# Moving seven weight splits on ScalarE from inside the residual and h2 loop to behind it

## The chip, the cores and the metric

One Trainium2 chip, 8 cores, one program on all of them. The time is the device time in microseconds of the slowest core for one execution. Two times differ measurably when they are about 0.5% apart.

## The reference

One layer of a streaming encoder for a prompt of 2048 tokens and 8 streams of 16 new tokens, D_MODEL 1024, D_FF 2816. The part around the change:

```python
x = x + gt1[:, None, :] * rms_norm(merged @ w_out, g_post_mix)
h2 = modulate(rms_norm(x, g_pre_ffn), sh2, sc2)
g_conv, new_ffn = causal_dwconv(h2 @ w_gate, ffn_hist, ffn_conv_w, ffn_conv_b)
f = (jax.nn.gelu(g_conv, approximate=True) * (h2 @ w_up)) @ w_down
x = x + gt2[:, None, :] * rms_norm(f, g_post_ffn)
```

Ahead of it stands token mixing (attention and a conformer convolution), all in float32.

## The kernel before

Each core takes 256 tokens of the prompt, a halo before them, and one stream of 16 tokens; features lie on the 128 partitions, tokens on the columns (274 of them in the part that matters here, 272 at the end). Weights are read by every core in full, in 160 units of 128 x 1024 words, two units to a pair and to a DMA.

Products are made in two halves. A float32 weight unit is split into a high part (`w_hi`, float16) and a low part (`w_lo`, bfloat16, the rest), and so are the activations; a product is three matmuls (hi·hi, hi·lo, lo·hi). The split of a unit runs over three engines:
- SP's queue loads pairs into four places of `raw`; it refills a place when both units of its pair have their low part.
- ScalarE makes `w_hi` (L869, in `high_parts(last)`: it splits every unit up to number `last` that it has not yet done).
- GpSimd makes `w_lo` (L559) for most units, in the order of the units, each as soon as its `w_hi` is there; VectorE makes `w_lo` (L1114, in `vector_lows`) for the others. Of the MLP's units VectorE has `up` 3, 5, 7, ...

The order of units is written out: `gate 0, up 0, gate 1, up 1, ...` and then the 22 units of `down`. All five engines run their program in order; semaphores are counted.

The stage of the change, the residual and h2 loop, has eight passes, one for each 128 features k. In a pass VectorE multiplies the output projection by the RMS row (L1514), adds it to `xres` (L1518, `x1_ready`), and makes the low part of h2 for the pass before (L1507, two instructions: 258 columns of the prompt, 16 of the stream; `h_ready`). ScalarE waits for `x1_ready`, makes the high part of h2 (L1051, L1052; `h_hi`, for which L1507 waits) and the squares of x (L1054), which VectorE adds up (L1477). TensorE multiplies each finished k with the first five gate and up units (L577). When the squares are summed, TensorE adds them over the partitions (L619, `token_sums`), VectorE and ScalarE take the root (L1177, L875 `root("ffn")`, L1187 to L1192), and TensorE spreads it over the partitions (L630, `spread`).

Then the MLP loop over i = 0 to 21. VectorE: `w_lo` of a unit where it is due (L1114), scale the gate tile and free its bank (L1554 to L1556), the low half of f of the step before (L1545), three taps of the convolution (L1563, L1565 twice), the up tile (L1574, L1575), and the product (L1586, two instructions). In i = 0 it also makes the coefficients of the last norm (L1151, L1156, L1166, L1172). ScalarE: the padded gate tile (L1066, L1069 to L1071, `gate_ready`), gelu (L1079), a `w_hi`, the high half of f (L1082), a `w_hi`. TensorE goes ahead of both through a ring of six PSUM banks, so that gate 3 waits until VectorE has read gate 0, and gate 4 until it has read gate 1. The down projection's first tile takes f step by step as it comes, the other seven follow.

Of the kernel before, what the change touches and what calls it, by code (L numbers as in the profile page):

```python
# [93 lines left out]
UNIT = {name: u for u, name in enumerate(STREAM)}  # L94
# [39 lines left out]
def whole_by_vector(u):  # L134

    return low_by_vector(u) and UNIT["out", 5] <= u < UNIT["gate", 0]
# [115 lines left out]
def streaming_layer(nc, consts, x, w, cache_k, cache_v,  # L252
                    y, kp, vp, convp, convs, ffnt, k_old, v_old, k_new, v_new):
    with ExitStack() as ctx:
# [217 lines left out]
        def wait_raw_and_slot(eng, u):  # L472

            n = u // 2
            eng.wait_ge(w_in[n % RAW_PAIRS], 16 * (n // RAW_PAIRS + 1))
            if SLOT_BEFORE[u] is not None:
                wait_used(eng, SLOT_BEFORE[u])
# [17 lines left out]
        def raw_unit(u):  # L495
            return raw[:, u // 2 % RAW_PAIRS, u % 2]
# [4 lines left out]
        def quarters(kind):  # L501
            _, n, width = NORMS[kind]
            return [min(c * width, n - width) for c in range(4)], n, width
# [68 lines left out]
        def _(pe):  # L572
# [18 lines left out]
            def ada_product(u):  # L591

                _, part, k = STREAM[u]
                wait_low(pe, u)
                if part == 0 and k % 2 == 0 and k > 0:

                    pe.wait_ge(mod_ready, k // 2)
                if part == 5 and k == 0:
                    pe.wait_ge(mod_ready, EARLY + 2)
                out = psum[:, BANK[ADA_TILE[u]], LATE_COL:LATE_COL + 4] if u in ADA_TILE else ada_columns(part, k, k + 1)  # L600
                for kt in range(KD):
                    for a in (w_hi, w_lo):
                        ins = pe.matmul(out, a[:, SLOT[u], kt, :], cond4[:, kt, :],  # L603
                                        start=kt == 0 and a is w_hi, stop=kt == KD - 1 and a is w_lo)
                ins.then_inc(ada_mm, 1)
# [254 lines left out]
        def _(act):  # L860
            highs = [0]

            def high_parts(last):

                while highs[0] <= min(last, UNITS - 1):
                    u = highs[0]
                    if not whole_by_vector(u):
                        wait_raw_and_slot(act, u)
                        act.activation(w_hi[:, SLOT[u]], raw_unit(u), ACT.Copy).then_inc(hi_done, 1)  # L869
                    highs[0] += 1  # L870

            def root(kind):
                _, n, width = NORMS[kind]
                act.wait_ge(var_ready, NORMS[kind][0] + 1)
                act.activation(token[0:width, 1, :], token[0:width, 0, :], ACT.Sqrt).then_inc(root_ready, 1)  # L875
# [173 lines left out]
            for k in range(KD):  # L1049
                act.wait_ge(x1_ready, k + 1)  # L1050
                act.activation(h2[:, 0, k, 0:MS], xres[:, k, M0:S0], ACT.Copy, scale=mod[:, 4, k, 0:1])  # L1051
                act.activation(h2[:, 0, k, MS:MC], xres[:, k, S0:XC], ACT.Copy, scale=mod[:, 4, k, 1:2])\  # L1052
                   .then_inc(h_hi, 1)
                act.activation(sq[:, k, :], xres[:, k, M0:XC], ACT.Square).then_inc(x1_sq, 1)  # L1054
                high_parts(UNIT["up", 2] + k)
            root("ffn")
            high_parts(UNIT["gate", 0] + MLP_LEAD)

# [46 lines left out]
        def _(dve):  # L1105
# [19 lines left out]
            def made(t):  # L1125
                dve.wait_ge(mm, t + 1)
                if t in TILE_ADA:
                    u = TILE_ADA[t]
                    _, part, k = STREAM[u]
                    dve.wait_ge(ada_mm, sum(name[0] == "ada" for name in STREAM[:u + 1]))  # L1130
                    dve.tensor_copy(ada_late[:, part - 2, k, :], psum[:, BANK[t], LATE_COL:LATE_COL + 4])
                return psum[:, BANK[t], :]
# [594 lines left out]
```

## Time and profile before

| what | value |
|---|---|
| runs of the kernel before | 490.96 us median of 3 (488.67 to 491.11) |
| profiled execution, its time | 489.17 us |
| its longest span (core 6) | 487.4 us; the eight cores 473.8 to 487.4 us |
| PE, PEld busy | 406.3 us (83%), 323.3 us (66%) |
| DVE, ACT, POOL busy | 346.4 us (71%), 267.0 us (55%), 248.7 us (51%) |
| DMA | 88.23 MB, mean 181 GB/s |
| chain that ended last | PE 47%, DVE 32%, ACT 9%, issue 6%, DMA 4% |

PE is TensorE (matmuls), PEld its weight loads, DVE VectorE, ACT ScalarE, POOL GpSimd, SP the engine that issues most DMAs. Matmuls overlap, so busy time of PE says little of how full it is; gaps between instructions say more. The granted clock is the share of TensorE's full clock that the chip allowed: 1.00 is 2.4 GHz and 0.50 is 1.2 GHz.

### The profile page before, as it was taken

Reading aid. Unit: us, or ns where it says so; the run is one execution under the profiler, and the core shown is the slowest. Engines: PE = TensorE matmul, PEld = TensorE weight load, DVE = VectorE, ACT = ScalarE, POOL = GpSimd, SP = SyncE. Lnnn points to the kernel's source line nnn. Section 1 sums busy time; section 2 is a strip of 40 time slices with the busy share of each in tenths; the row PEclk is TensorE's granted clock in tenths of the full one; section 3 lists DMA queues with packets and bytes.
Section 4 is the critical chain, followed back from the end, with each engine's and each line's share of the span. In section 5 each row is a group of like instructions: output and inputs, shape, how many; then the busy total and the mean of one; then the engine's idle time right before and its main releaser. Section 6 shows DMA issues by size and latency. Waiting matters only on the chain.

```text
span 487.4 us, 9560 instructions; the slowest of 8 cores (473.8 to 487.4 us)
## 1 busy us (share of the span) xinstructions
PE 406.3 (83%) x3773; PEld 323.3 (66%) x3773; DVE 346.4 (71%) x743; ACT 267.0 (55%) x561; POOL 248.7 (51%) x119
## 2 busy tenths in 40 slices
PE   5346398899979969969934769999999997999993
PEld 5234276477757857757834557888888886888773
DVE  2799957867898995884987968867787887222305
ACT  3656539657655644934535635776777677432010
POOL 1356747998672891463457533566566533331001
PEclk9999789999998997997975989999999999998885
DMA  7986783778650881754666106556445654045002
GB/s 226 338 244 237 235 280 99 276 232 274 225 180 21 270 286 50 225 208 173 249 198 258 75 1 210 225 210 221 173 175 173 231 201 174 1 174 121 1 1 91
DMA packets 15197, 88.23 MB, mean 181 GB/s; under 512 B 3216, under 2 KB 4496, under 8 KB 4912
## 3 DMA queue, kind: packets, MB, share of 16 engines
q1 hardware_dynamic: 15008, 87.47, 52.5%
q8 instruction: 30, 0.49, 0.4%
q14 instruction: 15, 0.12, 0.1%
q10 hardware_dynamic: 144, 0.14, 0.1%
HBM read 86.14 MB, written 1.54 MB: 180 GB/s over the span
## 4 chain that ended last, share of the span: by engine, by line
PE 47%; DVE 32%; ACT 9%; issue 6%; DMA 4%; SPq 0%; DVEq 0%; ACTq 0%
PE banks L577 41%; DVE w_lo L1114 7%; DVE banks L1308 4%; ACT w_hi L869 3%; DMA xres<-in_x 3%; DVE banks L1565 3%; DVE h_words L1272 2%; DVE h_words L1507 2%; PE banks L603 2%; DVE banks L1563 2%; DMA raw<-in_w 1%; ACT conv_words L1069 1%; DVE banks L1586 1%; PE banks L704 1%; PE banks L630 1%
## 5 line engine op out<-in xcount | busy, mean ns | idle before, releaser
L559 POOL TENSOR_TENSOR w_lo<-raw,w_hi 128x1024 bf16<-128x1024 f32 x108 | 245.5, 2292 | 197.4 <-ACT w_hi L869 197.3
L577 PE MATMUL banks<-h_words,w_hi 128*128 128x276 f16 (+3 forms) x1184 | 226.8, 294 | 23.3 <-DVE h_words L1272 10.1
L869 ACT ACTIVATE w_hi<-raw 128x1024 f16<-128x1024 f32 x153 | 156.0, 1051 | 43.4 <-DMA raw<-in_w 43.3
L577 PE MATMUL banks<-h_words,w_lo 128*128 128x276 f16 (+3 forms) x592 | 173.7, 293 | 0.0
L577 PEld LDWEIGHTS banks<-h_words,w_hi 128*128 128x128 f16 x1184 | 116.8, 101 | 59.0 <-DVE h_words L1272 11.1
L1114 DVE TENSOR_TENSOR w_lo<-raw,w_hi 128x1024 bf16<-128x1024 f32 x52 | 80.6, 1563 | 8.0 <-ACT w_hi L869 7.7
L577 PEld LDWEIGHTS banks<-h_words,w_lo 128*128 128x128 bf16 x592 | 59.6, 101 | 16.2
L577 PE MATMUL banks<-shared,w_hi 128*128 128x272 f16 x352 | 67.8, 297 | 2.8 <-DVE shared L1545 2.8
L1308 DVE SCALAR_TENSOR_TENSOR banks<-glu,cst,banks 128x304 f32<-128x304 f32 x116 | 53.3, 532 | 0.0
L577 PE MATMUL banks<-shared,w_lo 128*128 128x272 f16 x176 | 52.3, 297 | 0.0
L577 PEld LDWEIGHTS banks<-shared,w_hi 128*128 128x128 f16 x352 | 36.4, 104 | 11.8 <-DVE shared L1545 3.1
L603 PE MATMUL banks<-cond,w_hi 128*128 128x4 f16 x384 | 24.0, 166 | 11.9 <-DVE mod L1156 8.3
L603 PEld LDWEIGHTS banks<-cond,w_hi 128*128 128x128 f16 x384 | 23.0, 100 | 13.5 <-issue 8.8
L577 PE MATMUL banks<-merged_words,w_hi 128*128 128x274 f16 x128 | 25.5, 301 | 4.7 <-DVE merged_words L1453 4.7
L1477 DVE TENSOR_TENSOR banks<-banks,gated 128x274 f32<-128x274 f32 (+1 forms) x15 | 6.6, 442 | 29.9 <-ACT gated L1092 29.9
L1563 DVE TENSOR_SCALAR banks<-conv_words,cst 128x274 f32<-128x274 f32 x22 | 12.4, 566 | 20.0 <-ACT conv_words L1071 20.0
L1079 ACT ACTIVATE conv_words<-banks 128x274 f32<-128x274 f32 x22 | 8.8, 399 | 31.3 <-DVE banks L1565 31.3
L603 PE MATMUL banks<-cond,w_lo 128*128 128x4 f16 x384 | 23.7, 165 | 0.0
L1565 DVE SCALAR_TENSOR_TENSOR banks<-conv_words,cst,banks 128x274 f32<-128x274 f32 x44 | 22.3, 507 | 1.6
L577 PE MATMUL banks<-att,w_hi 128*128 128x274 f16 x128 | 22.9, 280 | 0.5 <-DVE att L1437 0.4
L603 PEld LDWEIGHTS banks<-cond,w_lo 128*128 128x128 bf16 x384 | 21.6, 99 | 0.7
L577 PEld LDWEIGHTS banks<-shared,w_lo 128*128 128x128 bf16 x176 | 18.2, 104 | 4.4
(175 smaller groups left out, 488.1 us busy)
## 6 DMA issues: line engine op xcount, KB each, us to landing
raw<-in_w SPq DMA_DIRECT2D x80, 1024.0 KB, 6.2
xres<-in_x SPq DMA_DIRECT2D x2, 800.0 KB, 12.2
out_y<-xres SPq DMA_DIRECT2D x3, 272.0 KB, 2.2
cst<-in_consts SPq DMA_DIRECT2D x1, 485.0 KB, 4.9
out_y<-xres ACTq DMA_DIRECT2D x1, 136.0 KB, 2.0
out_y<-xres SPq DMA_DIRECT2D x1, 136.0 KB, 2.2
bias_s<-merged_words SPq DMA_DIRECT2D x8, 5.0 KB, 5.7
out_kp<-kk SPq DMA_DIRECT2D x1, 64.0 KB, 6.6
```

The source lines that it names most:

```text
L559: nc.gpsimd.tensor_tensor(w_lo[:, SLOT[u]], raw_unit(u), w_hi[:, SLOT[u]], ALU.subtract)\
L577: ins = pe.matmul(out, a[:, SLOT[u], wk, :], moving[:, xpart, k0 + n, cols], start=start and n == part == 0, stop=stop and n == len(tiles) ...
L603: ins = pe.matmul(out, a[:, SLOT[u], kt, :], cond4[:, kt, :], start=kt == 0 and a is w_hi, stop=kt == KD - 1 and a is w_lo)
L869: act.activation(w_hi[:, SLOT[u]], raw_unit(u), ACT.Copy).then_inc(hi_done, 1)
L1079: act.activation(gelu, gconv, ACT.Gelu_apprx_tanh).then_inc(gelu_ready, 1)
L1114: dve.tensor_tensor(w_lo[:, SLOT[u]], raw_unit(u), w_hi[:, SLOT[u]], ALU.subtract).then_inc(lo_vector, 1)
L1272: dve.scalar_tensor_tensor(out=h[:, 1, k, 0:S0], in0=hx[:, k, 0:S0], scalar=mod[:, 0, k, 0:1], in1=h[:, 0, k, 0:S0], op0=ALU.add, op1=ALU. ...
L1308: ins = dve.scalar_tensor_tensor(out=acc_c if j < TAPS - 1 else dw[:, c, :], in0=src, scalar=tap, in1=acc_c, op0=ALU.mult, op1=ALU.add)
L1477: ins = dve.tensor_tensor(acc[:, 0:n] if k == KD - 1 else total, sq[:, 0, 0:n] if k == 1 else total, sq[:, k, 0:n], ALU.add)
L1507: ins = dve.scalar_tensor_tensor(out=h2[:, 1, k, c], in0=xres[:, k, src], scalar=mod[:, 4, k, stream:stream + 1], in1=h2[:, 0, k, c], op0= ...
L1563: own.link(dve.tensor_scalar(gconv, src, tap, fconv_b[:, i:i + 1], ALU.mult, ALU.add))
L1565: ins = dve.scalar_tensor_tensor(out=gconv, in0=src, scalar=tap, in1=gconv, op0=ALU.mult, op1=ALU.add)
```

## The change

```diff
@@ -1052,7 +1052,6 @@
                 act.activation(h2[:, 0, k, MS:MC], xres[:, k, S0:XC], ACT.Copy, scale=mod[:, 4, k, 1:2])\
                    .then_inc(h_hi, 1)
                 act.activation(sq[:, k, :], xres[:, k, M0:XC], ACT.Square).then_inc(x1_sq, 1)
-                high_parts(UNIT["up", 2] + k)
             root("ffn")
             high_parts(UNIT["gate", 0] + MLP_LEAD)
```

The call in pass k split one unit (none in pass 0, since `up 2` is split ahead of the loop). Without it the call that already stands behind `root("ffn")`, with MLP_LEAD = 12, finds the units from `gate 3` to `gate 6` still to do. The order of instructions on the other engines is unchanged; line numbers behind the removed one are lower by one.

ScalarE's instructions before, from the first pass of the loop (the split inside passes 1 and 2):

```order
L1051 ACTIVATE h_words<-xres,mod 128x258
L1052 ACTIVATE h_words<-xres,mod 128x16
L1054 ACTIVATE gated<-xres 128x274
L869 ACTIVATE w_hi<-raw 128x1024
L1051 ACTIVATE h_words<-xres,mod 128x258
L1052 ACTIVATE h_words<-xres,mod 128x16
L1054 ACTIVATE gated<-xres 128x274
L869 ACTIVATE w_hi<-raw 128x1024
```

Passes 3 to 7 read the same; the last split stands right ahead of the root (L875). ScalarE's instructions in the changed kernel, from the last pass of the loop to the first step of the MLP:

```order
L1051 ACTIVATE h_words<-xres,mod 128x258
L1052 ACTIVATE h_words<-xres,mod 128x16
L1054 ACTIVATE gated<-xres 128x274
L875 ACTIVATE token<-token 69x4
L869 ACTIVATE w_hi<-raw 128x1024 x7
L1065 ACTIVATE conv_words<-cst 128x2
L1068 ACTIVATE conv_words<-conv_words,gate_shift 128x256
L1069 ACTIVATE conv_words<-conv_words,gate_shift 128x16
L1070 ACTIVATE conv_words<-conv_words,gate_shift 128x2
```

Seven splits (gate 3, up 3, gate 4, up 4, gate 5, up 5, gate 6) have moved from behind passes 1 to 7 to between the root and the first gate tile.

## Rows read from the trace of the kernel before

The rows in order of time read: start in us from the span's start, duration in us, engine, line, instruction, output<-inputs, shapes, how many in a row (x), and in brackets the idle time before it with what ended it.

**Rows 1.** Each core: span in us, mean granted TensorE clock (share of full).
```profile
core 2: 485.0 us, clock 0.887
...
core 6: 487.4 us, clock 0.918
```

**Rows 2.** Stages of core 6: busy us (instructions), then granted clock, DMA share, GB/s.
```profile
304.60:410.70 106.10, 106.10 (x902) 87.87 (x903) 84.20 (x229) 74.66 (x179) 61.79 (x27) 1.00 0.55 198
410.70:413.80 3.10, 0.30 (x4) 0.01 (x1) 2.35 (x7) 2.17 (x4) 0.28 (x1) 0.91 0.58 246
```

**Rows 3.** VectorE in order of time, the MLP: start, us, idle before.
```profile
404.51 0.57 DVE L1563 TENSOR_SCALAR banks<-conv_words,cst 128x274 f32<-128x274 f32 x1 [0.61 <-ACT conv_words L1071]
```

**Rows 4.** TensorE in order of time, in the h2 loop.
```profile
278.33 0.41 PE L577 MATMUL banks<-h_words,w_hi 128*128 128x276 f16 x2 [2.97 <-DVE h_words L1507]
...
285.99 0.66 PE L619 MATMUL banks<-ones,acc 128*69 128x1 f32 x8 [3.96 <-DVE acc L1477]
```

**Rows 5.** VectorE in order of time, in the h2 loop.
```profile
268.09 0.43 DVE L1518 TENSOR_TENSOR xres<-banks,xres 128x274 f32<-128x274 f32 x1
...
272.54 0.63 DVE L1507 SCALAR_TENSOR_TENSOR h_words<-xres,mod,h_words 128x258 f16<-128x258 f32 x2
...
274.40 3.87 DVE L1507 SCALAR_TENSOR_TENSOR h_words<-xres,mod,h_words 128x258 f16<-128x258 f32 x2 [0.18 <-ACT h_words L1052]
...
281.27 2.00 DVE L1507 SCALAR_TENSOR_TENSOR h_words<-xres,mod,h_words 128x258 f16<-128x258 f32 x2 [0.18 <-ACT h_words L1052]
283.19 0.43 DVE L1518 TENSOR_TENSOR xres<-banks,xres 128x274 f32<-128x274 f32 x1
```

**Rows 6.** GpSimd in order of time, in the h2 loop.
```profile
273.85 4.39 POOL L559 TENSOR_TENSOR w_lo<-raw,w_hi 128x1024 bf16<-128x1024 f32 x2 [2.87 <-ACT w_hi L869]
280.71 2.13 POOL L559 TENSOR_TENSOR w_lo<-raw,w_hi 128x1024 bf16<-128x1024 f32 x1 [2.47 <-ACT w_hi L869]
```

**Rows 7.** ScalarE in order of time, from the loop to the first MLP step.
```profile
256.71 3.88 ACT L869 ACTIVATE w_hi<-raw 128x1024 f16<-128x1024 f32 x4
...
283.65 0.51 ACT L1051 ACTIVATE h_words<-xres,mod 128x258 f16<-128x258 f32 x1 [1.15 <-DVE xres L1518]
...
286.88 0.20 ACT L875 ACTIVATE token<-token 69x4 f32<-69x4 f32 x1 [1.25 <-DVE token L1177]
...
293.38 0.51 ACT L1069 ACTIVATE conv_words<-conv_words,gate_shift 128x256 f32<-128x256 f32 x1 [6.20 <-DVE gate_shift L1556]
```

**Rows 8.** Stages of core 6, columns as in rows 2.
```profile
249.40:269.90 20.50, 9.87 (x160) 8.56 (x161) 15.53 (x30) 8.29 (x18) 11.94 (x6) 0.50 0.64 236
...
287.00:290.40 3.40, 3.40 (x18) 2.61 (x16) 1.53 (x6) 0.18 (x2) 0.82 (x1) 0.50 0.00 0
```

**Rows 9.** VectorE in order of time, first MLP step.
```profile
291.57 1.23 DVE L1114 TENSOR_TENSOR w_lo<-raw,w_hi 128x1024 bf16<-128x1024 f32 x1
...
296.98 0.18 DVE L1166 SCALAR_TENSOR_TENSOR mod<-mod,cst 128x16 f32<-128x16 f32 x1
...
297.26 2.50 DVE L1586 SCALAR_TENSOR_TENSOR banks<-conv_words,up_shift 128x256 f32<-128x256 f32 x2
```

**Rows 10.** GpSimd in order of time, first MLP step.
```profile
297.41 2.31 POOL L559 TENSOR_TENSOR w_lo<-raw,w_hi 128x1024 bf16<-128x1024 f32 x1 [9.59 <-ACT w_hi L869]
```

**Rows 11.** VectorE in order of time, early in the kernel.
```profile
36.31 1.48 DVE L1166 SCALAR_TENSOR_TENSOR mod<-mod,cst 128x4 f32<-128x4 f32 x1
```

**Rows 12.** GpSimd in order of time, early in the kernel.
```profile
33.26 4.52 POOL L559 TENSOR_TENSOR w_lo<-raw,w_hi 128x1024 bf16<-128x1024 f32 x2 [5.16 <-ACT w_hi L869]
```

**Rows 13.** TensorE in order of time, the first product of gate 4.
```profile
301.58 0.40 PE L577 MATMUL banks<-h_words,w_hi 128*128 128x276 f16 x2 [0.39 <-DVE gate_shift L1556]
```

**Rows 14.** Stages of core 6 in the down projection, columns as in rows 2.
```profile
413.30:416.70 3.40, 2.91 (x13) 1.90 (x14) 0.44 (x1) 3.37 (x7) 2.12 (x1) 0.50 0.00 0
...
443.50:475.00 31.50, 30.95 (x223) 23.91 (x220) 6.75 (x9) 5.99 (x16) 2.13 (x1) 0.81 0.14 31
```

**Rows 15.** The same columns for core 2.
```profile
400.00:422.00 22.00, 19.16 (x153) 15.31 (x151) 14.36 (x37) 16.92 (x38) 8.51 (x4) 0.92 0.39 144
```

## The prediction

> **What bounds the kernel now.** I read the page's head, then the cores, then the stages around the edit, then each engine's instructions in order of time there. The profiled execution has its longest span, 487.4 us, on core 6 [rows 1] and a time of 489.17 us, so 1.8 us lie around the span; it is 1.8 us under the median of the runs, 490.96 us, which is what I subtract from. TensorE is by far the busiest engine. It is still not what sets the pace in the two places that matter.
>
> The MLP stretch from 304.6 to 410.7 us shows TensorE full [rows 2], but then it has almost nothing to do for 3.1 us [rows 2]: it has consumed everything that VectorE and ScalarE had finished and waits for the last low half of f. In that stretch VectorE waits 0.6 us in a pass for ScalarE's gate_ready, not for TensorE [rows 3]; this row stands for the passes from i = 3 to 21 (1.4 us in every other one up to i = 16). So from the end of the h2 loop on, the chain VectorE–ScalarE sets when the down projection can run its last products, and TensorE has about 3 us in hand.
>
> In the residual and h2 loop (k = 0 to 7, 260 to 285 us) the clock of the stage is VectorE's passes: TensorE has holes of 2.97 and 3.96 us, ended by VectorE [rows 4].
>
> **What the edit removes.** In the loop VectorE's two L1507 instructions (low part of h2, 258 and 16 columns, both inputs in SBUF) take 0.63 us together in the pass at 272.54, but 3.87 at 274.40 and 2.00 at 281.27 [rows 5]; the pass at 269.40 reads like the one at 281.27. GpSimd's splits lie exactly there: two back to back from 273.85, one from 280.71 [rows 6], one more at 268.85. An instruction of VectorE that reads SBUF twice and meets a running GpSimd split stands until that split ends (281.27 + 2.00 = 283.27 against 280.71 + 2.13 = 282.84, plus the instruction and its pair). GpSimd's splits are released one after another by ScalarE's w_hi, which the edit takes out of the loop. So these three passes drop to 0.63: (2.00 − 0.63) twice + (3.87 − 0.63) = 5.98 us.
>
> A second, small part: L1518 of pass 2 starts at 268.09 and of pass 7 at 283.19 [rows 5], 15.10 us for five passes; less 5.98 leaves 9.12, or 1.82 a pass. The bare chain of a pass is L1518 0.43, ScalarE's L1051 and L1052 0.74 (from 283.65 [rows 7] to VectorE's next L1507 at 284.39), and L1507 0.63, less 0.05 where L1507 and the next L1518 overlap: about 1.75. The difference, 0.37 us in all, is ScalarE still in a split when xres is ready. It goes too. **Term 1: −6.35 us.** The split work before the loop (four w_hi at 256.71 [rows 7]) and the 4 us that it costs in pass 0 stay as they are.
>
> Can TensorE follow? It needs 15 matmuls per k, 0.117 us each at the full clock, so 1.76 us a pass against 1.75. Until 269.9 it is granted half the clock [rows 8], so its first 15, from 266.5, put it 1.7 us back. It ends k = 5 about 278.8 us, and the squares are now ready at 285.99 − 6.35 = 279.6. It just fits; on a core that gets its clock later the root may slip by up to 0.5 us. Nothing taken off for it.
>
> **What the edit adds behind the loop.** I count from the end of ScalarE's root, 286.88 + 0.20 = 287.1 [rows 7], as zero; in the changed kernel zero is at 280.7. The words of the change say eight units; the order shows seven, and behind the root, so the root is not held up. Seven w_hi at 0.95 us (3.88 for four) end at +0.95, +1.9, ... +6.6. Five of these units are GpSimd's, two VectorE's (up 3, up 5).
>
> ScalarE: its L1069 of i = 0 began at +6.3 (293.38 [rows 7]); now it comes after the seventh split, +6.65. **Lateness 0.34 us**, which i = 0's L1563 inherits.
>
> GpSimd: it starts at +1.03 and then runs five splits of 2.13 us back to back, and i = 0's up 6 (w_hi about +10.6) as the sixth. Five of VectorE's instructions in i = 0 and at the head of i = 1 read SBUF twice: L1114 (up 3), L1166, two L1586, and L1114 (up 5). Before, GpSimd rested from 287.8 to 297.4 and only the second L1586 was caught: the pair took 2.50 us [rows 9] beside the split at 297.41 [rows 10]. Now:
> - L1114 of up 3 began at +4.5 (291.57 [rows 9]). TensorE's k = 6 products and half of spread ran at half clock before, 287.0 to 290.4 [rows 8], behind the 3.96 us hole; that hole is gone, so spread comes about 1.4 us sooner and L1114 arrives at +3.0. It meets the first split until +3.15 and ends +4.25; GpSimd's second split is held by 1.05 meanwhile. All this is hidden, since ScalarE is not free before +6.65.
> - GpSimd's splits then end at +6.3, +8.4, +10.5, +12.6, +15.0.
> - L1166 (mod from mod and cst, 128x16) was at +9.9 [rows 9], now +10.24, and waits to +10.5. That such a tiny one is caught is shown early in the kernel: 1.48 us at 36.31 [rows 11] beside GpSimd's pair of splits from 33.26 to 37.78 [rows 12], against 0.18 here.
> - The first L1586 comes at +10.7, just inside the fifth split, and gets in at +12.6; the second meets the sixth, and ends at **+15.0**. Before, the pair ended at +12.66. L1114 of up 5 follows at once, uncaught, as before.
> So **term 2: +2.36 us** on VectorE's chain from i = 0 to i = 1. It is not sensitive to where exactly each instruction lands: whichever of them slips past, the next in line meets the same sixth split, and GpSimd's backlog ends at +15.
>
> From i = 1 on every distance is as before. The low halves of gate 3, gate 4, up 4 are ready at +3, +6, +8, TensorE wants them at +7, +13, +20. SP's refills of raw wait for both lows of a pair; the first is free at +4.3 (was +5.7), the next at +8.4 (was at once), and ScalarE wants these words at +15 and later, 6 us being the time of a load. So the queue of SP hides its shift.
>
> TensorE: gate 4 needs gate 1's bank, which VectorE frees 2.36 us later; TensorE stands there about 4.2 us instead of 0.4 [rows 13], and may then run a few us at half clock (after the 3.96 us hole it did), a loss of up to 1.7 us. It has 3.1 us in hand at 410.7. So this costs nothing, but eats half of what it has.
>
> **Term 3: the clock at the down projection.** After the 3.1 us hole core 6 is granted 0.50 from 413.3 to 416.7 [rows 14]: 15 matmuls at 0.23 instead of 0.117, 1.65 us, and this is on the path. Core 2 shows the same, 0.92 over 400 to 422 us [rows 15] where the six besides it and core 6 are at 1.00. These are the two cores with the longest spans [rows 1]. With the hole shrunk to about 1.5 us the drop is likely gone. It acts on two of eight cores in this execution, but the time is that of the slowest; I take half of it: −0.8 us.
>
> **The skill's rule that weighs here.** Rows show waits only for instructions with two SBUF inputs. The Trainium skill, Advanced Engine Details and Errata, VectorE Performance Modes, says that a single-input copy with source and destination in SBUF can also use the second port, shared with GpSimd. No row shows the tiny copy L1172 beside a running split. By that rule L1172 would be caught by the fifth split and both L1586 by the sixth, i = 0 would end at +15.3, and the sum would be 0.3 us less gain.
>
> **Sum.** −6.35 + 2.36 − 0.8 = −4.8 us; 490.96 − 4.8 = **486.2 us**. Without the last term it is 487.0.
>
> **Rivals.**
> 1. *The backlog does not bite* (the L1586 pair slips past, or GpSimd's later splits are spread out): only ScalarE's 0.34 remains. −6.35 + 0.34 − 0.8 = −6.8, 484.2 us. For it: L1166 misses the gap by only 0.3 us. Against: six splits in a row have no gap.
> 2. *The gain is mostly given back*: TensorE falls further back than its 3.1 us, say by half clock twice and a late supply, or the backlog catches a further pair in i = 1 (another 2.1 us). −6.35 + 2.36 + 2.1 = −1.9, 489.1 us; with both, no change. For it: TensorE's stop at gate 4 is ten times longer. Against: its work from gate 4 to the down projection is fixed, and i = 1's GpSimd split ends before L1586.
> 3. *Slower*: the third clock level. Core 6 is granted 0.81 from 443.5 to 475 us [rows 14], in the down projection that TensorE bounds; each us there costs 0.19. The same work packed denser could bring that level earlier. It decides once it lasts some 25 us longer (4.8 / 0.19) on the slowest core; over the whole down projection, 61 us, it would be 30 us more, a price of 5.7, 491.9 us. Against: the stretch made denser is short and lies 150 us earlier.
> 4. *The edit does nothing*: excluded by the order, in which ScalarE's w_hi do leave the loop.
>
> **Chances.** Forecast 0.64 (484.9 to 487.8 by itself: term 3 whole or none, term 2 by 0.8 either way), rival 1 0.14, rival 2 0.16, rival 3 with all else that ends slower 0.06. Within 0.5% (2.5 us, about what can be told from no change) lies most of rival 2 and a little of the forecast. Faster: 0.64 × 0.95 + 0.14 + a little of rival 2, 0.76. Same 0.18, slower 0.06. The range takes in rival 1 and rival 2: 483.8 to 489.5.
>
> **What the changed profile would show.** Each L1507 pair from pass 1 on at 0.63 us and L1518 of passes 2 to 7 within 8.8 us; no GpSimd split from 266 us to the root; six in a row behind it; the L1586 pair of i = 0 at about 4.3 us; TensorE standing 4 us ahead of gate 4, and 1 to 2 us instead of 3 ahead of the last products of f. The forecast is wrong if the low parts stay slow without GpSimd beside them, if VectorE's passes from i = 1 on are longer than 5.4 us, or if TensorE has no hole left before the down projection.

## The result, and the profile after

| | median | lowest to highest | runs |
|---|---|---|---|
| before | 490.14 us | 488.67 to 491.11 | 4 |
| changed | 484.32 us | 484.0 to 486.07 | 4 |

The changed kernel takes 0.9887 of the time before, 95% interval 0.9839 to 0.9934: 5.8 us less, where 4.8 were predicted. (The 486.2 us of the prediction were counted from 490.96 us; with a fourth run the median before is 490.14.) Stages are compared below on cores that were granted the same clock there, because a granted clock of 0.81 of full falls in different stages from run to run and moves the time by more than the edit does.

The cores with the longest spans in the changed kernel, in columns as in [rows 1]; the profile is that of core 3:

```profile
core 2: 481.6 us, clock 0.884
core 3: 482.2 us, clock 0.881
...
core 6: 481.1 us, clock 0.893
```

The mean of all eight spans fell from 481.6 to 477.6 us, by 4.0 us.

VectorE in the residual and h2 loop, in order of time, the answer to [rows 5] (L1506, L1517 and L1585 are the former L1507, L1518 and L1586):

```profile
266.32 4.07 DVE L1506 SCALAR_TENSOR_TENSOR h_words<-xres,mod,h_words 128x258 f16<-128x258 f32 x2
270.31 0.43 DVE L1517 TENSOR_TENSOR xres<-banks,xres 128x274 f32<-128x274 f32 x1
...
275.04 0.63 DVE L1506 SCALAR_TENSOR_TENSOR h_words<-xres,mod,h_words 128x258 f16<-128x258 f32 x2
...
280.88 0.44 DVE L1517 TENSOR_TENSOR xres<-banks,xres 128x274 f32<-128x274 f32 x1
```

GpSimd from the loop to the second MLP step, the answer to [rows 6] and [rows 10]:

```profile
261.81 8.55 POOL L559 TENSOR_TENSOR w_lo<-raw,w_hi 128x1024 bf16<-128x1024 f32 x4 [4.17 <-ACT w_hi L869]
285.81 13.73 POOL L559 TENSOR_TENSOR w_lo<-raw,w_hi 128x1024 bf16<-128x1024 f32 x6 [15.45 <-ACT w_hi L869]
```

Pass 0 still pays 4.07 us beside the last of four earlier splits, which end at 270.36. From there to the root GpSimd rests, each L1506 pair takes 0.63 us, and the L1517 of passes 2 and 7 (272.07, in a row not shown, and 280.88) lie 8.8 us apart instead of 15.1.

Behind the root it is the other way round. ScalarE in order of time, then VectorE from the end of the first step's convolution, the answers to [rows 7] and [rows 9]:

```profile
284.58 0.21 ACT L875 ACTIVATE token<-token 69x4 f32<-69x4 f32 x1 [2.20 <-DVE token L1176]
284.69 6.72 ACT L869 ACTIVATE w_hi<-raw 128x1024 f16<-128x1024 f32 x7
...
291.41 0.49 ACT L1068 ACTIVATE conv_words<-conv_words,gate_shift 128x256 f32<-128x256 f32 x1
```

```profile
287.73 1.30 DVE L1113 TENSOR_TENSOR w_lo<-raw,w_hi 128x1024 bf16<-128x1024 f32 x1
...
292.32 0.57 DVE L1562 TENSOR_SCALAR banks<-conv_words,cst 128x274 f32<-128x274 f32 x1 [2.75 <-ACT conv_words L1070]
...
295.00 0.23 DVE L1165 SCALAR_TENSOR_TENSOR mod<-mod,cst 128x16 f32<-128x16 f32 x1
295.26 0.15 DVE L1171 COPY coefs_done<-ones 128x1 f32<-128x1 f32 x1
295.33 4.25 DVE L1585 SCALAR_TENSOR_TENSOR banks<-conv_words,up_shift 128x256 f32<-128x256 f32 x2
```

The L1585 pair enters beside GpSimd's fifth split and leaves at 299.58, with the sixth (285.81 + 13.73 = 299.54): 4.25 us where it took 2.50. In the next step TensorE shows what that costs it. The first row answers to [rows 13]. In the second TensorE takes the last low half of f, for which it waited 2.8 us before:

```profile
301.40 0.62 PE L577 MATMUL banks<-h_words,w_hi 128*128 128x276 f16 x2 [3.88 <-DVE gate_shift L1555]
...
413.65 0.40 PE L577 MATMUL banks<-shared,w_hi 128*128 128x272 f16 x2 [0.44 <-DVE shared L1544]
```

And by stages, columns as in [rows 2]:

```profile
299.80:306.60 6.80, 5.20 (x23) 3.43 (x24) 5.40 (x16) 5.12 (x13) 2.18 (x2) 0.51 0.58 166
306.60:413.50 106.90, 106.61 (x906) 87.98 (x903) 84.90 (x229) 74.51 (x179) 62.02 (x27) 1.00 0.58 196
413.50:470.00 56.50, 54.21 (x465) 45.34 (x465) 12.45 (x14) 17.13 (x34) 10.65 (x5) 1.00 0.29 66
```

After the stop of 3.88 us TensorE runs 6.8 us at half its clock (1.2 GHz). It then holds the full clock through the end of the MLP into the down projection: the half clock of [rows 14] at that place is gone, on all eight cores.

Something else stands there now on the three slowest cores, 2, 3 and 6. TensorE waits 1.7 to 1.9 us in the middle of the down projection for a low part, which is late because ScalarE waited for the load of the weights (8.6 us here, 6.8 us on core 1, where TensorE does not wait). Core 3, TensorE and ScalarE:

```profile
450.13 0.41 PE L577 MATMUL banks<-shared,w_hi 128*128 128x272 f16 x2 [1.91 <-DVE w_lo L1113]
...
445.73 2.00 ACT L869 ACTIVATE w_hi<-raw 128x1024 f16<-128x1024 f32 x2 [8.56 <-DMA raw<-in_w]
```

Before, cores 1 and 5 had such a wait, of 0.6 and 1.4 us, and the slowest had none.

I cut each core's span at the same five instructions: the first L1517 (pass 0), the reciprocal of the root, the gate scale L1553 of i = 1, the last low half of f, the end. In us:

| stage | before, cores 0, 1, 3, 4 | before, cores 2, 6 | before, cores 5, 7 | changed, all cores |
|---|---|---|---|---|
| pass 0 to root | 26.7 | 26.7 | 27.0, 27.1 | 20.4 to 20.5 |
| root to gate scale of i = 1 | 12.5 | 13.7 | 13.5, 13.3 | 15.8 |
| to the last low half of f | 112.5 to 112.6 | 112.5 | 112.6 | 112.5 to 112.6 |
| sum | 151.7 to 151.9 | 152.9 to 153.0 | 153.0 | 148.8 |

So the stages around the edit are worth 2.9 to 4.2 us, by core. The rest of the 5.8 us lies outside them.

### The profile page after: what moved, and what is told of

It reads as the page before. It is cut to its first block, busy times and chain, and to the rows that moved or that the text cites. A ratio compares the mean times of both kernels' runs of the same rounds, so it can differ in the third digit from the quotient of the medians.

```text
span 482.2 us, 9560 instructions; the slowest of 8 cores (472.7 to 482.2 us)
## 1 busy us (share of the span) xinstructions
PE 417.6 (87%) x3773; PEld 328.4 (68%) x3773; DVE 342.6 (71%) x743; ACT 267.8 (56%) x561; POOL 250.1 (52%) x119
## 4 chain that ended last, share of the span: by engine, by line
PE 35%; DVE 33%; ACT 13%; DMA 11%; issue 5%; POOL 1%; SPq 0%; DVEq 0%; ACTq 0%
PE banks L577 28%; DVE w_lo L1113 9%; DMA raw<-in_w 8%; ACT w_hi L869 6%; DVE banks L1564 5%; DMA xres<-in_x 3%; DVE banks L1562 3%; ACT conv_words L1068 2%; DVE h_words L1271 2%; DVE banks L1585 2%; PE banks L603 2%; PE banks L704 2%; POOL w_lo L559 1%; DVE conv_words L1553 1%; ACT conv_words L1069 1%
## 5 line engine op out<-in xcount | busy, mean ns | idle before, releaser
L577 PE MATMUL banks<-h_words,w_hi 128*128 128x276 f16 (+3 forms) x1184 | 238.9, 304 | 22.3 <-DVE h_words L1271 8.6
L577 PE MATMUL banks<-h_words,w_lo 128*128 128x276 f16 (+3 forms) x592 | 179.7, 304 | 0.0
L577 PEld LDWEIGHTS banks<-h_words,w_hi 128*128 128x128 f16 x1184 | 120.3, 104 | 62.5 <-DVE h_words L1271 9.8
L1113 DVE TENSOR_TENSOR w_lo<-raw,w_hi 128x1024 bf16<-128x1024 f32 x52 | 75.4, 1463 | 9.5 <-ACT w_hi L869 9.2
L577 PEld LDWEIGHTS banks<-h_words,w_lo 128*128 128x128 bf16 x592 | 61.5, 104 | 18.6
L577 PE MATMUL banks<-shared,w_hi 128*128 128x272 f16 x352 | 61.3, 279 | 2.3 <-DVE w_lo L1113 1.9
L577 PE MATMUL banks<-shared,w_lo 128*128 128x272 f16 x176 | 49.1, 279 | 0.0
L577 PEld LDWEIGHTS banks<-shared,w_hi 128*128 128x128 f16 x352 | 34.3, 98 | 9.2 <-DVE w_lo L1113 2.2
L1562 DVE TENSOR_SCALAR banks<-conv_words,cst 128x274 f32<-128x274 f32 x22 | 12.5, 566 | 21.8 <-ACT conv_words L1070 21.8
L577 PE MATMUL banks<-att,w_hi 128*128 128x274 f16 x128 | 27.1, 314 | 0.0
L1585 DVE SCALAR_TENSOR_TENSOR banks<-conv_words,up_shift 128x256 f32<-128x256 f32 (+1 forms) x44 | 19.0, 478 | 2.4
```

The source lines that it names most:

```text
L577: ins = pe.matmul(out, a[:, SLOT[u], wk, :], moving[:, xpart, k0 + n, cols], start=start and n == part == 0, stop=stop and n == len(tiles) ...
L1113: dve.tensor_tensor(w_lo[:, SLOT[u]], raw_unit(u), w_hi[:, SLOT[u]], ALU.subtract).then_inc(lo_vector, 1)
L1562: own.link(dve.tensor_scalar(gconv, src, tap, fconv_b[:, i:i + 1], ALU.mult, ALU.add))
L1585: ins = dve.scalar_tensor_tensor(out=prod[:, cols], in0=up_scaled[:, cols], scalar=up_shift[:, stream:stream + 1], in1=gelu[:, act_cols], ...
```

## Experiments

The runs below were made on three other chips. There the 0.81 clock often falls inside the MLP on some cores; the MLP takes some 120 us and more on them instead of 112.5, and times are both higher and wider. So the time decides little, and the stages on cores at the full clock decide: where nothing was changed they mostly repeat within 0.1 us. Each edit is shown against the changed kernel unless another is named.

**Only GpSimd's share of the edit.** The kernel before, ScalarE's splits left in the loop, but GpSimd's low parts from gate 3 on wait for the root:

```diff
+                    if u == UNIT["gate", 3]:
+                        pool.wait_ge(root_ready, NORMS["ffn"][0] + 1)
```

> The kernel before, with ScalarE's seven w_hi left inside the loop; only GpSimd is held back: it waits for the root of the loop's norm before it makes the low part of gate 3. Port theory (VectorE's L1507 waits for GpSimd's running split): the L1507 pairs of passes 1 to 7 fall to 0.63 us each, and pass 0 to root, 26.7 us before and 20.5 in the changed kernel, becomes 20.8 (5.98 us less, ScalarE's 0.3 to 0.4 us of delay stays). Rival (ScalarE's splits are what slows the loop): it stays at 26.7 us. The backlog of GpSimd starts at the root, some 1 us sooner than in the changed kernel, and ScalarE is free, so root to gate 1 becomes about 15 us (13.7 before on core 6, 15.8 changed). In time 3 to 5 us less than before.

Core 3, VectorE and ScalarE in two passes of the loop, then VectorE and GpSimd behind the root (lines are one or two higher here; L1508 is the low part of h2, L870 w_hi, L1189 a step of the root, L1115 the low part of up 3):

```profile
264.78 0.64 DVE L1508 SCALAR_TENSOR_TENSOR h_words<-xres,mod,h_words 128x258 f16<-128x258 f32 x2 [0.30 <-ACT h_words L1053]
...
266.65 0.64 DVE L1508 SCALAR_TENSOR_TENSOR h_words<-xres,mod,h_words 128x258 f16<-128x258 f32 x2 [0.17 <-ACT h_words L1053]
...
264.98 1.04 ACT L870 ACTIVATE w_hi<-raw 128x1024 f16<-128x1024 f32 x1
266.85 1.04 ACT L870 ACTIVATE w_hi<-raw 128x1024 f16<-128x1024 f32 x1
...
277.05 1.98 DVE L1189 TENSOR_TENSOR banks<-token 69x4 f32<-69x4 f32 x1
...
281.57 2.69 DVE L1115 TENSOR_TENSOR w_lo<-raw,w_hi 128x1024 bf16<-128x1024 f32 x1
...
276.89 11.45 POOL L560 TENSOR_TENSOR w_lo<-raw,w_hi 128x1024 bf16<-128x1024 f32 x5 [15.13 <-ACT token L876]
```

With all of ScalarE's splits still in the loop, each L1508 pair takes 0.64 us, and the stage takes 21.08 us: 5.65 less than before. The last 0.63 us (to 20.45) is ScalarE: a pass is 1.87 us here and 1.76 in the changed kernel. So nine tenths of what the loop gains come from the GpSimd splits that the edit drags out of it, and not from the time of ScalarE's own. The five splits were then all ready at the root and caught L1189, a step of the root itself, and L1115: the next stage took 15.43 us. The time, 502.13 us (490.57 to 502.48) against 497.56 (485.12 to 502.36) for the kernel before on that chip, says nothing: two cores had the 0.81 clock throughout the MLP (125 us to the last low half of f instead of 112.5).

**Only the changed kernel's backlog.** The changed kernel, with GpSimd's last two of the six splits put behind the product of i = 0:

```diff
+                    if u == UNIT["gate", 6]:
+                        pool.wait_ge(prod_ready, 1)
```

> The changed kernel, with GpSimd waiting for the first product of the MLP (prod_ready 1) before the low part of gate 6, so that four splits instead of six follow the root in a row. Backlog theory: the L1586 pair of i = 0 meets no split after the fourth, and falls from 4.25 us to 0.6 to 1.0; root to gate 1 falls from 15.8 to about 12.2 us, some 3.5 us less time than the changed kernel. Rival (ScalarE's seven splits ahead of its gate tile are what costs): the pair stays long or the wait moves to ScalarE, root to gate 1 stays above 15 us. If TensorE and the supply of weights bound the MLP after all, root to gate 1 falls but the time does not.

Core 3, the product (now L1586) of i = 0 and i = 1, then GpSimd:

```profile
287.64 0.63 DVE L1586 SCALAR_TENSOR_TENSOR banks<-conv_words,up_shift 128x256 f32<-128x256 f32 x2
...
293.08 2.71 DVE L1586 SCALAR_TENSOR_TENSOR banks<-conv_words,up_shift 128x256 f32<-128x256 f32 x2
...
278.13 9.38 POOL L560 TENSOR_TENSOR w_lo<-raw,w_hi 128x1024 bf16<-128x1024 f32 x4 [15.45 <-ACT w_hi L870]
288.35 7.40 POOL L560 TENSOR_TENSOR w_lo<-raw,w_hi 128x1024 bf16<-128x1024 f32 x3 [0.84 <-DVE banks L1586]
```

The pair of i = 0 is free, root to gate scale is 12.2 us instead of 15.8, and TensorE stands 0.26 us at gate 4 instead of 3.88. But three splits in a row now reach to 295.75 and catch the pair of i = 1, and the MLP takes 114.5 us instead of 112.5. The sum from pass 0 is 147.2 us, 1.6 less than the changed kernel, where I expected some 3.5. The time was 491.47 us (488.68 to 508.15) beside 493.2 (478.51 to 494.11) for the changed kernel on the same chip. The changed kernel's repeat:

> The changed kernel itself, to have it in the same rounds as the other three: 0.987 to 0.992 of before.

Its median was 0.991 of the 497.56 us of the kernel before on that chip; the fastest run of each was 478.51 against 485.12 us.

**The same end by a shorter lead.** MLP_LEAD from 12 to 10: ScalarE has five splits to do behind the root, not seven.

```diff
-MLP_LEAD = 12
+MLP_LEAD = 10
```

> The changed kernel with MLP_LEAD 10 instead of 12: five w_hi behind the root instead of seven, and two units less ahead all through the MLP. Backlog theory: GpSimd has four splits in a row, done 10.5 us behind the root; ScalarE reaches its gate tile about 1.6 us sooner; the L1586 pair of i = 0 ends about 11 us behind the root instead of 15: root to gate 1 about 12 us instead of 15.8, time 3.5 to 4 us less than the changed kernel, 1.8 to 2% less than before. Rival (the lead is needed: the MLP's supply runs dry with two units less): passes from i = 1 on get longer than 5.4 us and the time is that of before or more.

Core 3, VectorE behind the root, then TensorE ahead of the last products of f:

```profile
285.23 2.02 DVE L1165 SCALAR_TENSOR_TENSOR mod<-mod,cst 128x16 f32<-128x16 f32 x1
287.28 0.15 DVE L1171 COPY coefs_done<-ones 128x1 f32<-128x1 f32 x1
287.35 0.63 DVE L1585 SCALAR_TENSOR_TENSOR banks<-conv_words,up_shift 128x256 f32<-128x256 f32 x2
...
405.34 0.64 PE L577 MATMUL banks<-shared,w_hi 128*128 128x272 f16 x2 [3.76 <-DVE shared L1544]
```

The lateness of ScalarE is gone (the first tap comes at +5.7 us from the root instead of +7.5), but L1165 arrives beside the fourth split and waits 2.02 us, so the next gate scale is at 12.2 us all the same. Every second MLP step, and towards the end every one, then waits for ScalarE's w_hi: the MLP takes 115.8 us instead of 112.5. The sum is 148.5, nearly the changed kernel's 148.8; the time was 489.57 us (488.87 to 492.04). What the shorter backlog gives the shorter lead takes again.

**Ahead of the root instead of behind it.**

```diff
-            root("ffn")
             high_parts(UNIT["gate", 0] + MLP_LEAD)
+            root("ffn")
```

> The changed kernel with the seven w_hi ahead of the root of the loop's norm instead of behind it. If what the edit gains hangs on their place behind the root: ScalarE's root comes 3.5 to 4 us later, pass 0 to root (VectorE's reciprocal) 24 to 24.5 us instead of 20.45; GpSimd's backlog ends as early as before, so root to gate 1 falls from 15.8 to about 12.5 us; together about the same or 0.5 us worse. If the place does not matter: pass 0 to root stays 20.45 us.

Core 6, ScalarE and VectorE at the root:

```profile
281.07 6.72 ACT L869 ACTIVATE w_hi<-raw 128x1024 f16<-128x1024 f32 x7
...
287.92 0.17 DVE L1186 RECIPROCAL token<-token 69x4 f32<-69x4 f32 x1 [4.59 <-ACT token L875]
```

The root waits 4.3 us longer than it must; root to gate scale is then 13.8 us, since GpSimd's backlog is over before the product, which meets one split as before. The sum is 151.1, 2.3 us worse than the changed kernel and hardly better than before, where I expected at most 0.5 worse than the changed kernel. (Three runs, 507.91 us in the median; the profiled one took 504.82 us, with the 0.81 clock in the MLP on cores 0 to 3.)

**Both holds.** The changed kernel with gate 6 behind the product of i = 0 and gate 7 behind that of i = 1:

```diff
+                    if u == UNIT["gate", 6]:
+                        pool.wait_ge(prod_ready, 1)
+                    if u == UNIT["gate", 7]:
+                        pool.wait_ge(prod_ready, 2)
```

> The changed kernel with GpSimd's splits let through in two portions: gate 6 waits for the first product of the MLP, gate 7 for the second. Backlog theory: as in hold_two_splits the first L1586 pair is free (root to gate 1 12.2 us), and i = 1's pair, which there met the third of three splits in a row (the step took 6.38 us instead of 4.31), now meets at most the end of the second; the MLP from gate 1 on takes 113 to 113.5 us instead of 114.5, and the sum is 2.7 us under the changed kernel's on a core at full clock, 3 us at most in time. If the 2 us that hold_two_splits gave back had another cause (the supply of weights), it stays at 114.5.

GpSimd on core 3, and TensorE ahead of the last products of f:

```profile
278.23 9.38 POOL L562 TENSOR_TENSOR w_lo<-raw,w_hi 128x1024 bf16<-128x1024 f32 x4 [15.47 <-ACT w_hi L872]
288.46 5.12 POOL L562 TENSOR_TENSOR w_lo<-raw,w_hi 128x1024 bf16<-128x1024 f32 x2 [0.85 <-DVE banks L1588]
...
402.54 0.41 PE L580 MATMUL banks<-shared,w_hi 128*128 128x272 f16 x2 [2.92 <-DVE shared L1547]
```

All of the backlog's cost comes back: 20.45, 12.2, and 112.6 us, in sum 145.3, 3.5 under the changed kernel, where I expected 2.7. TensorE has its 2.9 us in hand again. 490.75 us (489.87 to 493.65) against 497.62 (485.86 to 517.17) for the kernel before. The changed kernel ran beside them:

> The changed kernel in the same rounds: 0.987 to 0.992 of before; 2.5 us more than hold_spread, 3.5 to 4 us more than early_four_held.

It took 497.84 us (491.44 to 507.27), no gain in the median, where I expected some 1%. That median says little. It falls between four runs of 491.4 to 493.9 us and four of 501.8 to 507.3; of the eleven of the kernel before one took 485.9, six 496.0 to 498.3 and four 506.9 to 517.2. In each of the eight at least two cores had a mean clock under 0.90, so this neither shows a gain nor refutes one. In the profiled run cores 0 to 3 (471.8 to 475.6 us) show the stages of the first profile to 0.1 us; on cores 4 to 7 (489.4 to 490.9) TensorE has a low clock, core 5:

```profile
226.00:388.00 162.00, 149.70 (x1218) 116.47 (x1216) 122.22 (x281) 96.28 (x226) 89.59 (x39) 0.78 0.51 176
```

With it the MLP takes 120 to 121 us. Of the 3.5 us that both holds give at the full clock, 1.1 to 3 are left there (sums of 156.2 and 156.5 us against 157.6 to 159.2). No profile has the kernel before with this clock in the MLP, so what the edit itself is worth there is not shown.

**Pass 0's 4 us too.** The four splits ahead of the loop cost pass 0 its 4 us. Making them before the first root instead, while TensorE multiplies the output projection:

```diff
-            high_parts(UNIT["out", KD - 1] + LEAD)
+            high_parts(UNIT["up", 2])
             root("post")
```

> The changed kernel, and the four splits that stood between the root of the output norm and the loop (gate 1 to up 2) moved ahead of that root, where ScalarE stands idle for 7 us. Port theory: GpSimd's four low parts end about when pass 0 begins, so L1522 falls from 1.3 to 0.2 us and the L1507 pair of pass 0 from 4.07 to 0.63; pass 0 to root falls from 20.45 to 16 us, or to 17 where TensorE, which starts at half clock, is now the later one. Ahead of it L1166 and L1188 of the output norm meet GpSimd and give back 1.5 to 2 us: 2.5 to 3 us less time than the changed kernel. Rival (pass 0 is long for another reason, the wait for the first h2 columns): it stays near 20 us.

Core 2, VectorE around the root of the norm before the loop, then GpSimd:

```profile
250.22 2.04 DVE L1150 TENSOR_TENSOR ada_sum<-ada_late,cst 128x16 f32<-128x16 f32 x2
252.28 2.07 DVE L1155 TENSOR_TENSOR mod<-ada_late,ada_sum 128x16 f32<-128x16 f32 x2
254.46 1.92 DVE L1165 SCALAR_TENSOR_TENSOR mod<-mod,cst 128x16 f32<-128x16 f32 x1
...
259.19 1.35 DVE L1187 TENSOR_TENSOR banks<-token 69x4 f32<-69x4 f32 x1
...
250.01 10.50 POOL L559 TENSOR_TENSOR w_lo<-raw,w_hi 128x1024 bf16<-128x1024 f32 x5 [1.15 <-ACT w_hi L869]
```

The loop drops to 16.8 to 17.6 us as expected. But from VectorE's second square on the stage before it grows by 4.9 us on four cores and 2.7 on the other four, where I expected 1.5 to 2: the same splits now catch three tiny coefficient steps and a step of the root. 493.03 us (492.24 to 501.79) against 497.62 (483.66 to 500.73) for the kernel before on that chip. Together with the hold of gate 6:

> The kernel of early_four, with GpSimd holding gate 6 and up 6 until the first product of the MLP, as in hold_two_splits. If the two effects are independent: pass 0 to root as in early_four, root to gate 1 12.2 us, MLP from gate 1 on 114.5 us (2 us longer, as the held splits meet i = 1's L1586), 4 to 5 us less time than the changed kernel; the best version so far.

The loop was 16.3 us, root to gate scale 12.2, the MLP 114.5, all as expected, and the stage ahead again 2.6 us longer on one core and 4.8 on seven; 490.21 us (487.42 to 491.88). Over both stretches that is about 1 us less than the changed kernel on seven cores, where I expected 4 to 5. The kernel before, once more on that chip, for the stages:

> The kernel before itself, for its stages on this chip: pass 0 to root 26.7 us, root to gate 1 12.5 to 13.7 us, MLP from gate 1 on 112.5 us where a core has its full clock, and about 120 us on cores that are granted 0.81 through the MLP, if that level has nothing to do with the edit; if the edit's denser TensorE work brings the level, no core of this run has it in the MLP.

Its profiled run, 482.11 us, had no 0.81 clock on any core: loop 26.7 us on seven of eight cores, root to gate scale 12.5 to 14.5, MLP 112.5, down projection 66.7 to 69.4. The other run took 499.15 us, with mean clocks of 0.87 to 0.89 on cores 0 to 3, though the kernel is the same. I had written that a profile without that clock in the MLP would speak for the edit as what brings it. One quiet execution is not enough for that, with the other run beside it, and whether the edit has a part in it stays open.

**All of it, with GpSimd held where VectorE is on the path.** The early four, both holds, and gate 1's low part behind the sums of the norm before:

```diff
+                    if u == UNIT["gate", 1]:
+                        pool.wait_ge(sums_ready, NORMS["post"][0] + 1)
```

> The kernel of hold_spread, and early_four's four w_hi ahead of the root of the output norm, but with GpSimd waiting for the squares' sum before it begins on them, so that the coefficients (L1150, L1155, L1165) do not meet it. In early_four these took 6 us instead of 0.8 and gave back the whole gain. Now: VectorE's sixth square to pass 0 14.3 us (13.1 changed, 17.8 in early_four), pass 0 to root 17.5 to 18.5 us (20.45 changed, 16.3 in early_four_hold_two): 1 to 1.5 us less than hold_spread. Rival: the pieces of the port's cost only move, and the sum over both stretches stays at 33.5 us as in the changed kernel.

The stage ahead grows by 1.8 us only (one step of the root is caught, core 3 below), the loop takes 16.3 us on every core, and the sum with the stage ahead is 2.4 us less than with the two holds alone, where I expected 1 to 1.5.

```profile
251.67 1.97 DVE L1192 TENSOR_TENSOR banks<-token 69x4 f32<-69x4 f32 x1
```

The time was 487.09 us (476.37 to 488.69) against 497.62 (485.86 to 517.17) for the kernel before: the fastest version, about 2% under it, by the medians and by the fastest run of each. It loses 1.5 us elsewhere: TensorE's 2.95 us without work are back, and seven of eight cores run 3.4 us at half clock behind them (down projection 69 to 70 us, against 67.6 on the one that does not).

## Why the prediction was right, and where it was off

**Term 1, −6.35 us: right, −6.3 on six cores, −6.5 and −6.7 on cores 5 and 7, whose root was later before.** Its split was 5.98 for GpSimd's splits and 0.37 for ScalarE's; the runs give 5.65 and 0.63.

**Term 2, +2.36 us: the mechanism right, the size right for core 6 (+2.1) and too small for four others (+3.3); cores 5 and 7 have +2.3 and +2.5.** The pair enters and leaves where I said (from zero, the end of the root, +10.5 to +14.8; predicted +10.7 to +15.0). L1113 is caught by the first split, but at its end: 1.30 us. ScalarE's lateness is 0.32. Only L1165 did not wait, and it makes no difference, as said: the next in line meets the same sixth split. Holding two splits back gives 3.6 us of this stage back, and nothing else was changed: it is the backlog. What I left out: I counted distances of core 6, which before had 1.2 us of half clock on TensorE between root and gate scale. On cores that did not have it, 1.2 us more is lost. The chain gained 2.9 to 3.1 us on cores 0, 1, 3, 4 and 4.1 to 4.2 on the others, the two slowest among them.

**TensorE's slack: enough, but with little to spare.** It stood 3.88 us (about 4.2 predicted). The half clock behind it cost more than the 1.7 us I allowed: of 2.8 us in hand 0.4 to 0.65 were left on the five cores that had 6.8 us of it, 1.35 on the two with 3.4 us, and all of it on core 4, which stood as long and had none. I predicted 1 to 2. So it is the half clock that eats the slack, not the stop, and on five cores 0.5 us more of such loss would have been on the path.

**Term 3, −0.8 us: the half clock went, but the slowest cores did not get its price.** The half clock at the down projection's start is gone on all cores, and it was on the two slowest before, where it cost 1.6 us. But on the three slowest cores of the changed kernel the wait of 1.7 to 1.9 us for a low part, shown above, takes as much again: from the last low half of f to the sums of the last norm they need 56.8 to 57.1 us, core 2 before needed 56.6, and an undisturbed core needs 55.0 in both kernels. I had no term for that wait. It comes and goes in other profiles of both kernels (0.2 to 1.8 us), and whether the edit has a part in it is not shown.

That the half clock went because the hole shrank fits the other runs, but is not shown either. On cores at the full clock with a hole under 2 us (14 of them, in both kernels) there was no half clock behind it. With 2.0 to 3.0 us it goes both ways: two of eight cores before, none of six with both holds, seven of eight with the early four and all holds, and three of the four with the splits ahead of the root. Of these core 4 had the smallest hole, 2.01 us, and the half clock behind it (the second row, columns as in [rows 2]), while core 6 with 2.80 us had none:

```profile
412.04 0.41 PE L577 MATMUL banks<-shared,w_hi 128*128 128x272 f16 x2 [2.01 <-DVE shared L1544]
...
412.40:415.70 3.30, 3.30 (x17) 2.20 (x15) 0.00 (x0) 3.27 (x8) 2.12 (x1) 0.50 0.00 0
```

With 3.3 to 3.9 us it came on 15 cores of 16. So the length of the hole alone does not decide it.

**How −5.8 comes about.** Terms 1 and 2 together are −4.0 forecast and −4.2 measured on core 6. The profiled spans add up as follows, core 6 before to core 3 changed, in us: pass 0 starts later, +4.0 (260.4 to 264.4); loop −6.3; root to gate scale +2.1; MLP 0; down projection −5.0 (74.1 to 69.1). In all −5.2. The first and the last item have much to do with where the 0.81 clock fell: core 6 had it at the end [rows 14] and 0.93 over 82 to 225 us, core 3 of the changed kernel the other way round:

```profile
82.00:225.00 143.00, 138.39 (x1166) 102.30 (x1164) 114.25 (x264) 86.20 (x186) 92.80 (x42) 0.81 0.60 195
```

The two kernels are the same up to there, so the edit did not start this one; whether it has a part in the other I cannot say. Nor is it all of the first item: core 3 had the same clock there in both kernels, and its pass 0 starts at 261.2 us before and at 264.4 in the changed one. So the loop and the backlog were forecast rightly, but that the total came within 1 us is in part luck: items of 4 and 5 us outside these stages, most of which had no term, nearly cancel.

**The rivals.** The backlog that does not bite is refuted by the 4.25 us pair. That most is given back is refuted on the first chip; its half, TensorE falling back by the half clock, came within 0.5 us of true. The third clock level did not fall into the down projection of the changed kernel on the first chip. On the others it fell into the MLP in several versions, the changed kernel among them. What decides when that level falls stays open: in the profiles it began between 63 and 83 us, near 226, near 297 or near 444 us, and no run moved it at will.

**The rule on copies.** The tiny copy L1171 ran in 0.15 us at 295.26, while GpSimd's splits ran back to back from 285.81 to 299.54, so it was not caught and the sum stays without its 0.3 us. I had read the rule too widely. The Trainium skill, Advanced Engine Details and Errata, VectorE Performance Modes, gives a further condition for the mode of a copy that uses both ports: the major dimension has to be even in source and destination, or odd, above one and equal. A copy of one column, 128x1, does not meet it, and the trace agrees. The Trainium skill, SBUF — State Buffer, has a section, SBUF: two separate sides, by which one of the two engines is blocked while the other holds the shared port. The rows here agree: the L1585 pair, with two SBUF inputs, takes 0.63 us alone and 2.50 to 4.25 beside splits.

## What to carry to other kernels

When two engines share a port, the cost of moving work is set by what the third engine's order releases: follow each released instruction to where it will run, and look at which two-input instructions of the other engine stand there, the tiny ones too. A backlog that must be worked off goes where that engine waits for something else, and a wait on an event of the other engine (here the product) keeps it out of the way; one such wait only moved part of the cost to the next step, two removed it. And before a gain on one chain is counted, ask how much the next engine has in hand, and which granted clock it will have after the stop.

## What the runs showed of the hardware that I had not expected

- VectorE's waiting instruction gets in at the gap between two splits of GpSimd, and GpSimd's stream stretches by it (six splits 13.73 us instead of six times 2.13 = 12.8).
- An instruction of 128x16 words or of 69x4, with two SBUF inputs, can wait nearly a whole split of 2.13 us, as one of 128x256 does: they took 2.02 and 1.98 us instead of 0.2.
- A granted clock of 0.81, between the two levels, stands for some 140 to 165 us at a time (30 and 35 us where it began at 444, near the end), on most cores once in an execution or not at all, and always on two neighbouring cores together (0 and 1, 2 and 3, 4 and 5, or 6 and 7). In the changed kernel's first profile these were cores 2 and 3 and cores 6 and 7, in others all four of a die or all eight cores. It ends while TensorE is as full as before: on core 5 above, 0.78 up to 388 us and 0.99 in the 32 us behind it. In the MLP it costs 7 to 14 us, more than the edit gives. The Trainium skill, TensorE: Matmul & The Clock Gate, Part 1: The HAM clock gate, tells of a current limiter at 13/16 of the clock that takes a whole die of four cores while the load lasts; the rows agree on the level, and differ in that one pair of a die often has it alone and in that it ends under the same load.
